# Decoder trunk: the two projection tiles of each mixer part put back to back

**Profiler page.** How to read it: one execution, slowest core, us unless ns; L and a number is a source line. 1 busy time by engine, 2 the same in 40 slices (tenths; PEclk the granted TensorE clock), 3 DMA queues, 4 the chain that set the end, 5 groups by cost and what they waited for, 6 DMA issues and landing times.

```text
span 924.5 us, 17112 instructions
## 1 busy us (share of the span) xinstructions
PE 849.7 (92%) x6402; PEld 789.5 (85%) x6402; DVE 572.5 (62%) x1234; ACT 444.9 (48%) x920; POOL 363.1 (39%) x330
## 2 busy tenths in 40 slices
PE   5889999997689999999999999989858999999996
PEld 4879977885489999999989988779538999999996
DVE  4558873764657777762546897475366776776342
ACT  4453552535536565553444355353464556564332
POOL 1312410431215555567652231043121555556652
PEclk9989998999799999999999999999999899999999
DMA  8655631487144565645548664138813465654532
GB/s 265 169 130 168 189 97 47 137 219 218 46 119 126 167 172 151 180 131 191 158 133 194 184 182 122 46 115 226 233 47 103 126 169 153 181 157 152 160 126 69
DMA packets 209660, 137.67 MB, mean 149 GB/s; under 512 B 23732, under 2 KB 202460, under 8 KB 209580
## 3 DMA queue, kind: packets, MB, share of 16 engines
q1 hardware_dynamic: 199904, 111.11, 42.9%
q0 software_dynamic: 8544, 22.85, 8.5%
q10 hardware_dynamic: 1131, 2.64, 0.8%
HBM read 131.13 MB, written 5.44 MB: 148 GB/s over the span
## 4 chain that ended last, share of the span: by engine, by line
PE 71%; DVE 10%; ACT 6%; issue 6%; POOL 2%; DVEq 2%; DMA 1%; POOLq 0%; ACTq 0%; SPq 0%
PE banks L1218 19%; PE banks L1219 18%; PE banks L1220 18%; DVE ring_r L1722 3%; PE banks L1213 2%; PE banks L1432 1%; ACT vals_r L1102 1%; ACT keysT_r L1102 1%; PE banks L1332 1%; DVE phase L1991 1%; PE banks L1537 1%; PE banks L1314 1%; PE banks L1322 1%; PE banks L1503 1%; ACT phase L1155 1%
## 5 line engine op out<-in xcount | busy, mean ns | idle before, releaser
L1220 PE MATMUL banks<-mix_r,ring_r 128*128 128x288 f32 x1008 | 302.8, 300 | 0.0
L1220 PEld LDWEIGHTS banks<-mix_r,ring_r 128*128 128x128 f32 x1008 | 196.1, 195 | 0.0
L1218 PE MATMUL banks<-mix_r,ring_r 128*128 128x288 f32 x480 | 151.3, 315 | 13.6 <-DVE ring_r L1722 5.3
L865 POOL TENSOR_TENSOR ring_r<-ring,keysT_r 128x512 fp32r<-128x512 f32 (+2 forms) x36 | 103.9, 2886 | 68.8 <-ACT keysT_r L1102 68.1
L1991 DVE SCALAR_TENSOR_TENSOR phase<-banks,fpar,phase 128x255 f32<-128x255 f32 (+1 forms) x176 | 84.6, 481 | 66.4 <-ACT phase L1157 59.6
L1219 PE MATMUL banks<-XG_r,keysT_r 128*128 128x288 f32 x384 | 114.4, 298 | 0.0
L1218 PEld LDWEIGHTS banks<-mix_r,ring_r 128*128 128x128 f32 x480 | 94.0, 196 | 20.4 <-issue 13.4
L1102 ACT CAST ring_r<-ring 128x1024 fp32r<-128x1024 f32 x60 | 62.4, 1046 | 100.5 <-DMA ring<-in_w_in 68.5
L865 POOL TENSOR_TENSOR ring_r<-ring,vals_r 128x512 fp32r<-128x512 f32 (+2 forms) x32 | 91.4, 2855 | 47.6 <-ACT vals_r L1102 47.1
L1219 PE MATMUL banks<-XG_r,ring_r 128*128 128x288 f32 x352 | 106.4, 302 | 0.0
L1220 PE MATMUL banks<-phase_r,ring_r 128*128 128x288 f32 x352 | 103.7, 295 | 0.0
(11 more groups left out here) (298 smaller groups left out, 2056.0 us busy)
## 6 DMA issues: line engine op xcount, KB each, us to landing
ring<-in_w_up SPq DMA_DIRECT2D x88, 512.0 KB, 5.2
ring<-in_w_in SPq DMA_DIRECT2D x36, 512.0 KB, 3.9
ring<-in_w_down SPq DMA_DIRECT2D x16, 1024.0 KB, 5.2
ring<-in_w_down SPq DMA_DIRECT2D x8, 768.0 KB, 4.9
rawk<-in_cache_k POOLq DMA_DIRECT2D x32, 128.0 KB, 2.8
vals<-in_cache_v POOLq DMA_DIRECT2D x32, 128.0 KB, 2.4
ring<-in_w_in SPq DMA_DIRECT2D x16, 256.0 KB, 4.0
rawk<-in_cache_mem_k POOLq DMA_DIRECT2D x16, 256.0 KB, 5.0
```

The lines of the kernel that those rows point to most:

```text
L865: g_.tensor_tensor(lo[:, cols], both[:, cols], hi_part[:, cols].bitcast(F32), ALU.subtract).then_inc(w_lo_pool, 1)
L1218: mm(out_, hi_w, hi_x, start=start, stop=False)
L1220: return mm(out_, lo_w, hi_x, start=False, stop=stop)
```

**Old kernel.**

| what | value |
|---|---|
| median of 3 runs | 922.76 us (921.92 to 927.53) |
| profiled execution | 926.38 us, span 924.5 us |
| TensorE matmul busy | 849.7 us (92%) |
| VectorE, ScalarE, GpSimd busy | 572.5, 444.9, 363.1 us |
| TensorE on the chain that ended last | 71% of the span |
| VectorE low subtraction of a 1024-column piece, L1722 | 1260 ns mean, x60 |
| ScalarE high cast of a 1024-column piece, L1102 | 1046 ns mean, x60 |

**Computes.**

```python
def mixer_layer(x, pos, attn, hg_state, conv_prev, g, w_in_l, w_out_l, lb, norm_g, cw):
    h = rmsnorm(x, g) @ w_in_l
    q, k, v, hq, hf, hi, hg, cb, cc, ch = jnp.split(h, idx, axis=-1)
    q = rope(...); k = rope(...)
    a = attn(q, k, v)                       # causal softmax attention, 8 heads over 4
    o_h, S = hgrn2_mixer(hq, hf, hi, hg, lb, norm_g, hg_state)
    yc, conv_new = causal_dwconv(cc * ch, conv_prev, cw)
    y = jnp.concatenate([a, o_h, cb * yc], axis=-1) @ w_out_l
    return x + y, k, v, S, conv_new
```

**Change tried.** The calls in `layer_schedule` change their order. In nine parts (hq, hi, k, q1, v, cc, ch, cb, hg) the second tile follows the first at once, and the pieces that stood between them come behind the second. `ao` of the three first head groups moves behind the next `level`. Nothing else differs.

```diff
--- before.py
+++ after.py
@@ -182,18 +182,18 @@
         a("D", "fpar")
         a("op", "bounds")
     project("hq", 0)
+    project("hq", 1)
     a("A", "turn_past", 0)
-    project("hq", 1)
     project("hi", 0)
-    a("A", "turn_past", 1)
     project("hi", 1)
     a("op", "gates")
     if first:
         a("op", "mem_rms")
+    a("A", "turn_past", 1)
     project("k", 0)
+    project("k", 1)
     for t in range(3):
         a("A", "turn_hi", t)
-    project("k", 1)
     a("A", "turn_past", 2)
     for i in (0, 1):
         a("D", "diag", i)
@@ -209,53 +209,53 @@
     a("D", "rope", "k", 1)
     level(1)
     project("q1", 0)
+    project("q1", 1)
     if first:
         for k in range(KT_D // 2, KT_D):
             a("A", "turn_mem", k)
     for t in range(3):
         a("A", "turn_k", t)
-    project("q1", 1)
     a("A", "turn_past", 4)
     a("D", "rope", "q", 0)
     a("D", "rope", "q", 1)
     level(2)
     project("v", 0)
+    project("v", 1)
     a("D", "rope", "q", 2)
-    project("v", 1)
     a("A", "turn_past", 5)
     a("D", "rope", "q", 3)
     a("op", "sq")
     level(4)
+    project("cc", 0)
+    project("cc", 1)
     a("D", "cstate_in")
-    project("cc", 0)
     for t in range(3):
         a("A", "turn_v", t)
     scores(0)
-    project("cc", 1)
     a("A", "turn_past", 6)
     level(8)
     a("op", "anorm", 0)
     project("ch", 0)
+    project("ch", 1)
     turn_probs(0)
     scores(1)
-    project("ch", 1)
-    a("A", "ao", 0)
     a("A", "turn_past", 7)
     level(16)
+    a("A", "ao", 0)
     a("op", "anorm", 1)
     project("cb", 0)
+    project("cb", 1)
     turn_probs(1)
     scores(2)
-    project("cb", 1)
+    level(32)
     a("A", "ao", 1)
-    level(32)
     a("op", "anorm", 2)
     project("hg", 0)
+    project("hg", 1)
     turn_probs(2)
     scores(3)
-    project("hg", 1)
+    level(64)
     a("A", "ao", 2)
-    level(64)
     a("op", "anorm", 3)
     a("A", "ss", 0)
     turn_probs(3)
```

**Forecast.** TensorE, busy 92% of the span, was taken to set the pace, so order pays only through waits. 922.8 + 5.6 + 2.4 + 0.8 + 1 - 2 = 930.6 us; predicted 930 us, 80% range 923 to 936.

**After the run.** Run time went up by 0.79%.

The changed kernel took 931.38 us (median of 7 runs, 929.33 to 934.0), the kernel before 922.76 us (7 runs, 921.81 to 929.91). The ratio is 1.0079, 95% interval 1.0058 to 1.0099: slower by 7.3 us (0.0079 x 922.76). The profiled execution took 930.55 us, span 928.4 us. Its span differs from that of before by 3.9 us only, as the profiled execution of before, 926.38 us, lay above its median.

What follows compares the result with a forecast made beforehand.

Steps and rivals of the forecast that it cites:

- The joins give back 2 us: Where tiles now follow at once, seven joins fewer per layer: gaps of 0.1 to 0.2 us give back about 2 us.
- The last softmax loses its cover: End of the mixer input: last transposes near 139.8 instead of 136.96, costing 2.8 us a layer, 5.6 us.
- The weight cast ahead of the copies: ScalarE's cast runs ahead of copies for head group 0's value product: costs 1.2 us a layer, 2.4 us.
- The diagonal products: In layer 0 they now wait for key tile 1's bank too: 0.8 us stays.
- The clock: TensorE's clock sinks after such waits and may cost another 1 us.
- The way to the other side: Last softmax takes 6 us instead of 9, new waits vanish, 2 us gain from joined tiles remains: 921 us.

Runs made afterwards that it cites:

- the middle alone: The kernel before with the new order in q1, v, cc, ch and cb only; 929.71 us, ratio 1.0054 (1.0026 to 1.0082).

**Why the prediction was right in its sum, and where its terms were off.**

The main cause of the measured 7.3 us: with both tiles ahead, the pieces that wait for ScalarE and VectorE have lost the tile that covered them. TensorE's waits in the mixer input grew from 11.0 to 15.9 us over the two layers, above all by the value product of the third head group (2.8 us in each), and the joins give back only about half of that. By the estimate of point 5 the rest of the loss goes with a lower granted clock. The lost cover was tested from two sides. With another tile of matrix work (3.7 us) put into the gap the changed kernel took 923.62 us, ratio 0.9988 to the kernel before; yet the kernel before with the same tile moved took 918.71 us (0.9947), so this takes away only about half of what the change costs. With two blocks of ScalarE's work put behind the copies that TensorE waits for, TensorE's order untouched, it took 928.26 us (1.0026, 0.9998 to 1.0054), so ScalarE's place in the queue probably carries a part; either block alone gave 931.7 and 930.18 us, which can't be told from the changed kernel.

1. *The joins give back 2 us, from gaps of 0.1 to 0.2 us at each of seven.* Near in sum, wrong in its make-up. From the matmuls of level 8 to those of level 32 the kernel before took 21.29 us in layer 0 (100.55 to 121.84) and 21.33 in layer 1, the changed one 20.67 and 19.93 (99.59 to 120.26, 541.19 to 561.12). The latter leaves out one value product of 0.81 us and holds waits of 1.02 and 0.27 us; set right, both are 20.46 to 20.47. So the joins of ch and cb gave 0.8 us a layer. That of hg gave 0.5: from level 32 to level 64, with the same pieces and no wait, 10.28 and 10.27 us before, 9.75 and 9.73 after. Those of q1, v and cc gave nothing: in layer 1 the three steps between level 1 and level 8 took 9.91, 9.26 and 9.98 us before, 9.93, 9.27 and 10.08 after. Together that is about 2.5 us; the key part's join can't be read apart from its waits.

2. *The last softmax loses its cover: 2.8 us a layer, 5.6 in all.* The mechanism was as forecast: ScalarE's four scalings (the prediction's casts), a table load and the sigmoid (129.19 to 132.80) ahead of the copies, the last transposes later. In the traces the size was too large: with the last part (hg) alone reordered in the kernel before, the last transposes came 2.2 and 2.0 us later. The last scores did come 3.1 us later, but the chain from their end took 8.1 us where it had taken 9.0. In whole time that kernel took 931.76 us, 4.8 us more (1.8 to 7.9), which doesn't exclude 5.6. The table load took 1.28 us, as the page "ScalarE activation tables: per-element evaluation and per-set limits" of the Trainium skill has it in "What a function is on this engine" (1283 ns).

3. *The weight cast ahead of the copies: 1.2 us a layer, 2.4 in all.* The wait was there, ahead of the first head group's value product, but it depends on when the weights land: 1.02 and 0.27 us in the changed kernel, 0.39 and 2.14 in the one with other cover. That is 1.3 us here, half the term. With this cast alone put behind the copies the kernel took 930.18 us (1.0058), which the runs can't tell from the changed kernel.

   Both steps rest on ScalarE taking its work in the order written. The trace shows it: the transposes of the third head group were done by 129.32 us (128.50 + 0.82), yet their copies start at 132.80, behind the sigmoid. The Trainium skill says so in "TensorE: Matmul & The Clock Gate", section "Architectural detail: the array is 16× 32×32, not 1× 128×128": "ACT/DVE are strict FIFO".

4. *The diagonal products: 0.8 us in layer 0.* Wrong in size and in place. They did wait for the second key tile's emptying (57.21 to 57.66 us; they start at 57.76), but VectorE came to the first one 1.34 us sooner than before (55.71 against 57.05). So the waits around them in layer 0 grew only from 4.3 us (3.37, and 0.91 ahead of the next tile) to 4.6 (1.89 and 2.70). The 1.89 us are a wait that the prediction didn't name: the bank of these products is that of the second past-key transposes, whose copy on ScalarE now stands behind the norm of the memory and ended at 53.80, just ahead of their start at 53.90. In layer 1, where none was forecast, 0.19 and 0.66 us came up, and 0.4 us more ahead of an early tile (2.61 against 2.17). With the key part's order alone the kernel took 925.45 us, ratio 0.9998: nothing that counts in whole time.

5. *The clock: 1 us.* Too small. The granted clock averaged 0.963 over the 7 runs after and 0.967 over the 79 runs of the kernel before beside the experiments, which is a comparison over different groups of runs. Span times clock averages 895.3 us after and 893.2 before, 2.1 us apart, while the mean times, 931.6 and 925.3, lie 6.3 us apart: by this rough estimate about 4 us go with the clock. With the 3.7 us tile in the gap the changed kernel's clock averaged 0.9705 over 12 runs, so the clock came back together with the cover. Why it is lower is only partly seen: after the 2.77 us wait the four passes at 135.20 took 1.06 us, at a granted clock of 0.50, where the same four took 0.63 before. But the kernel before also ran at 0.50 after its own wait of 2.17 us (137 to 141 us), and with the weight cast moved the same 2.77 us wait was followed by a clock of 1.00 (134 to 137 us).

The sum, 930.6 us, came out near 931.38 because the tail and the cast were taken too large and the clock too small; that these misses cancel is luck. It was right as a total and not in every term. The way to the other side, a last softmax of 6 us with which the waits vanish, didn't come: from the end of the last scores to the transposes it took 8.97 us before (127.99 to 136.96) and 8.08 after (130.17 to 138.25). With ScalarE's gate work moved behind the last exponentials it did take 6.3 us, and the transposes still waited 3.1 us, the whole kernel 931.7 us: so a faster softmax alone doesn't make the waits vanish.

What stays open: the costs of the last part and of the middle alone, 0.52% and 0.54%, add to more than the 0.79% of the whole, but with intervals of 0.2 to 0.3% to either side the difference is within the noise, and the middle alone makes a seam of its own. With the last part alone put back the changed kernel took 932.25 us (1.0093), with a new wait of 1.28 us at that seam. How the half of the loss that the other tile left divides between the last transposes' remaining wait (1.25 us in each layer), the cast's wait and the clock isn't settled.

**What to carry to other kernels.**

Where one list orders all engines, a tile of matrix work between two dependent pieces is cover for the other engines. Before joining tiles, measure each chain from its first piece to the one that waits (here 8 to 9 us), and look at what else stands in the other engines' queues between the two. Here a join was worth 0 to 0.5 us, one uncovered chain 2 to 3. The better use of this profile was the wait that was already there: with a 3.7 us tile moved into it, the kernel before fell from 924.83 to 918.71 us (ratio 0.9947).

**What the runs showed of the hardware that was not expected.**

The same code, in the same order, took quite different times by the granted clock. The cross-attention of layer 0, whose order is the same in all three kernels, took from its first query projection to the output projection 32.6 us in the kernel before, 31.0 in the changed one and 36.3 in the kernel before with only the parts from q1 to cb reordered, although TensorE's waits in it were the fewest there (6.0 us, against 6.5 and 7.5). The windows from 218 to 236 us in the changed kernel and in that last one (us, busy time by engine, granted clock, DMA):

```profile
218.00:236.00 18.00, 12.96 (x92) 8.78 (x93) 9.29 (x21) 14.08 (x31) 6.73 (x4) 1.00 0.52 147
```

```profile
218.00:236.00 18.00, 16.48 (x99) 8.92 (x100) 6.74 (x23) 9.30 (x27) 3.67 (x8) 0.54 0.73 198
```

The clock was 1.00 (2.4 GHz) in the one and 0.54 in the other, nearly all of the 18 us at 1.2 GHz. Nor does one wait fix what follows: after the 2.77 us wait ahead of the value product of the third head group, the changed kernel and the one with the weight cast moved ran at the two levels (134 to 137 us, the same columns):

```profile
134.00:137.00 3.00, 3.00 (x24) 2.20 (x25) 1.21 (x5) 2.99 (x10) 0.00 (x0) 0.50 0.00 0
```

```profile
134.00:137.00 3.00, 2.14 (x31) 1.27 (x27) 1.16 (x5) 2.97 (x10) 0.00 (x0) 1.00 0.00 0
```

The last transposes came 8.08 us after the end of the last scores in both (130.17 to 138.25, 130.09 to 138.17). A single pair of traces can't price a change of 0.5% here; the intervals over many runs had to.
